# Fetching the second half of the tokens later at the start of a macaron FFN kernel

### Which function is being tuned?

```python
mod = (silu(c) @ w_ada + b_ada).reshape(bsz, 9, D)          # shift, scale, gate x 3
# sandwich(x, y_fn, ...): RMSNorm before and after each sub-layer
h = rms_norm(x, g_pre) * (1.0 + scale) + shift               # FFN 1: mod 0 and 1
y = rms_norm((silu(h @ w_gate1) * (h @ w_up1)) @ w_down1, g_post)
x = x + 0.5 * gate * y                                       # mod 2
# ... the mixer takes mod 3 to 5, FFN 2 takes mod 6 to 8
```

### What was edited?

The transfers of tiles 4 to 7 stand behind weight group 4 in the queue, where they stood behind group 1. Their fronts move from ahead of unit 0 (tiles 4, 5, 6) and unit 1 (tile 7) to hooks 9, 10 and 11; their backs move from hooks 1 to 4 to hooks 11, 12 (two of them) and 13. The root of their norm is taken on GpSimd (`rstd`: add and power) and no longer by Sqrt on ScalarE and a reciprocal on VectorE (`rstd_act`). The six adaLN items, the gate row and the mixer's scale move from hooks 12, 13, 17, 18, 22, 23, 14 and 24 to 15, 16, 19, 20, 24, 25, 17 and 26.

```diff
-    def first_tiles():
-        for t in range(4, 7):
-            front(X[:, t, :], [("X", t)], t - 4, rstd_act)
-
     def hooks_first():
-        def h1():
-            back(0, 4, 0, 6)
-            front(X[:, 7, :], [("X", 7)], 0, rstd_act)
+        def fronts(ts):
+            for t in ts:
+                front(X[:, t, :], [("X", t)], t % 4 % 3)
 
         def gates():
             make_gg(0, 0.5)
             load_gg(0)
-        a = {1: [h1], 2: [lambda: back(0, 5, 1, 6)], 3: [lambda: back(0, 6, 2, 6)], 4: [lambda: back(0, 7, 0, 6)]}
-        for n, i in enumerate((12, 13, 17, 18, 22, 23)):
-            a[i] = [lambda n=n: ada_item(2 + n // 2, n % 2)]
-        a[11] = [lambda: wd_piece(0, 10)]
-        a[14] = [gates]
-        a[24] = [lambda: make_gmod(1)]
+        a = {9: [lambda: fronts((4, 5))], 10: [lambda: fronts((6,))],
+             11: [lambda: wd_piece(0, 10), lambda: back(0, 4, 0, 6), lambda: fronts((7,))],
+             12: [lambda: back(0, 5, 1, 6), lambda: back(0, 6, 2, 6)], 13: [lambda: back(0, 7, 0, 6)]}
+        for n, i in enumerate((15, 16, 19, 20, 24, 25)):
+            a.setdefault(i, []).append(lambda n=n: ada_item(2 + n // 2, n % 2))
+        a[17] = [gates]
+        a[26] = [lambda: make_gmod(1)]
         return a
...
-    ring_after[plans[0][("gu", 0, 1)]] = [lambda: x_first(range(4, TPH))]
+    ring_after[plans[0][("gu", 0, 4)]] = [lambda: x_first(range(4, TPH))]
...
     start_block_evac(0)
-    first_tiles()
     for hf in range(2):
```

### What does the profiler show before the change?

How to read it: one execution, slowest core, us unless ns; L and a number is a source line. 1 busy time by engine, 2 the same in 40 slices (tenths; PEclk the granted TensorE clock), 3 DMA queues, 4 the chain that set the end, 5 groups by cost and what they waited for, 6 DMA issues and landing times.

```text
span 1393.0 us, 21268 instructions; the slowest of 8 cores (1380.8 to 1393.0 us)
## 1 busy us (share of the span) xinstructions
PE 1291.6 (93%) x7661; PEld 631.1 (45%) x7661; DVE 469.6 (34%) x870; ACT 446.0 (32%) x876; POOL 186.6 (13%) x374
## 2 busy tenths in 40 slices
PE   2598999999899999999999999999988899999997
PEld 1244444554445544444444444444544454444443
DVE  2321112453554445221443111243244444522122
ACT  2521111333555553211332111233465555321110
POOL 3000101122111112000321001012011011200000
PEclk9999999999999999999999999999999999999999
DMA  9998957749125338995457564302521332899111
GB/s 174 201 172 146 167 94 120 131 76 167 16 36 119 67 61 134 168 163 141 140 164 167 110 132 82 72 1 46 96 42 31 62 65 58 144 172 168 44 48 60
DMA packets 32094, 148.21 MB, mean 106 GB/s; under 512 B 3274, under 2 KB 8567, under 8 KB 20344
## 3 DMA queue, kind: packets, MB, share of 16 engines
q0 software_dynamic: 26128, 129.64, 52.3%
q1 hardware_dynamic: 5864, 17.22, 3.6%
HBM read 258.36 MB, written 8.40 MB: 192 GB/s over the span
## 4 chain that ended last, share of the span: by engine, by line
PE 84%; DMA 6%; DVE 4%; issue 3%; ACT 2%; POOL 1%; another core or an unknown queue 0%; DVEq 0%; ACTq 0%; POOLq 0%
PE psall L660 20%; PE psall L619 16%; PE psall L622 16%; PE psall L774 9%; PE psall L695 6%; PE psall L984 4%; DMA X<-x 3%; PE psall L709 2%; PE psall L882 2%; PE psall L912 1%; PE psall L877 1%; DMA R<-w_ada 1%; PE psall L650 1%; DMA RING<-w_gu 1%; PE psall L525 1%
## 5 line engine op out<-in xcount | busy, mean ns | idle before, releaser
L660 PE MATMUL psall<-R 128*128 128x512 bf16 x1320 | 288.6, 379 | 0.0
L619 PE MATMUL psall<-HT,RING 128*128 128x512 bf16 x928 | 222.1, 383 | 4.9 <-DMA RING<-w_gu 4.9
L629 DVE TENSOR_TENSOR R<-SG,psall 128x512 bf16<-128x512 f32 x136 | 93.5, 688 | 375.3 <-ACT SG L627 354.3
L622 PE MATMUL psall<-HT,RING 128*128 128x512 bf16 x928 | 219.2, 379 | 0.0
L627 ACT ACTIVATE SG<-psall 128x512 f32<-128x512 f32 x136 | 81.2, 597 | 381.4 <-PE psall L622 381.4
L660 PEld LDWEIGHTS psall<-R 128*128 128x128 bf16 x1320 | 128.3, 98 | 151.3
L774 PE MATMUL psall<-HT,RING 128*128 128x512 bf16 x640 | 147.2, 382 | 4.2 <-ACT HT L510 1.6
L619 PEld LDWEIGHTS psall<-HT,RING 128*128 128x128 bf16 x928 | 90.9, 99 | 114.1 <-issue 8.3
L622 PEld LDWEIGHTS psall<-HT,RING 128*128 128x128 bf16 x928 | 90.9, 98 | 109.8 <-issue 0.5
L569 DVE TENSOR_TENSOR XH<-psall,GG 128x1024 f32<-128x1024 f32 x48 | 58.7, 1223 | 205.5 <-ACT SG L561 188.9
L561 ACT ACTIVATE SG<-psall 128x1024 bf16<-128x1024 f32 x48 | 49.2, 1024 | 237.7 <-PE psall L660 189.1
(11 more groups left out here) (136 smaller groups left out, 1113.7 us busy)
## 6 DMA issues: line engine op xcount, KB each, us to landing
RING<-w_gu POOLq DMA_DIRECT2D x53, 1024.0 KB, 9.3
R<-w_down POOLq DMA_DIRECT2D x44, 512.0 KB, 15.4
R<-w_ada POOLq DMA_DIRECT2D x10, 1024.0 KB, 21.0
RING<-w_in POOLq DMA_DIRECT2D x10, 1024.0 KB, 9.7
RING<-w_ada POOLq DMA_DIRECT2D x8, 1024.0 KB, 9.3
out<-X SPq DMA_DIRECT2D x16, 512.0 KB, 2.7
R<-w_gu POOLq DMA_DIRECT2D x5, 1024.0 KB, 57.0
X<-x POOLq DMA_DIRECT2D x8, 512.0 KB, 28.0
```

Of the source, the lines that this page charges most:

```text
L619: e.matmul(PS[bG][:], lhsT=rb[:, k, jj * 128:(jj + 1) * 128], rhs=HT[:, k, tb * 512:(tb + 1) * 512], start=(k == 0), stop=(k == 7))
L622: ins = e.matmul(PS[bU][:], lhsT=rb[:, k, 256 + jj * 128:256 + (jj + 1) * 128], rhs=HT[:, k, tb * 512:(tb + 1) * 512], start=(k == 0), sto ...
L629: S.op('dve', (lambda e, bU=bU, sgi=sgi, j=j, tb=tb: e.tensor_tensor(out=AT[:, tb, j, :], in0=SG[:, sgi, :], in1=PS[bU][:], op=ALU.mult)), ...
L660: ins = e.matmul(PS[bk][:], lhsT=AT[:, t // 4, j, (t % 4) * 128:(t % 4 + 1) * 128], rhs=WD[:, j, hh * 512:(hh + 1) * 512], start=(j == 0), ...
```

### What were the times without the change?

| what | before |
|---|---|
| time, median of 3 | 1392.88 us (1392.02 to 1393.11) |
| profiled execution's own time | 1394.55 us |
| its span, slowest core | 1393.0 us (cores 1380.8 to 1393.0) |
| TensorE busy over the span | 1291.6 us (93%) |
| TensorE busy from 45.91 to 79.13 us | 26.27 of 33.22 us |
| TensorE busy from 79.13 to 116.64 us | 31.52 of 37.51 us |
| ScalarE busy from 45.91 to 79.13 us | 17.96 of 33.22 us |
| mean busy share of the 16 DMA engines, 79.13 to 116.64 us | full (printed as 1.03) |

### Did it help?

Change in run time: -0.62%.

| what | after |
|---|---|
| time, median of 5 | 1384.60 us (1383.58 to 1386.10) |
| time of the kernel before beside it, median of 5 | 1392.88 us (1392.02 to 1393.74) |
| ratio, with its 95% interval | 0.9938 (0.9927 to 0.9949) |
| profiled execution's own time, its span | 1383.58 us, 1382.0 us (cores 1373.8 to 1382.0) |
| mean span of the eight cores, profiled execution | 1377.9 us (before: 1386.5 us) |

The kernel became faster by 8.3 us, 0.6%. The time is inside the range on record; the gain of about 11 us in the forecast was 2.6 us too large.

A forecast was written before the change was run, and what follows sets the result against it. The prediction held the kernel's start bound by the one DMA queue and TensorE in turn. Tiles 4 to 7 start 15 us sooner, 3.7 come back, about 11 remain: 1392.9 - 11 gives 1382.0 us, range 1378.0 to 1387.5.

The forecast's parts named there:

- the gain of about 11 us in the forecast: At the gate row: 15 us won at the first unit of tiles 4 to 7, of which 3.7 us come back.
- The wait for tile 4 would go: At the start: unit 1 follows unit 0 at once, without the 5.01 us wait for tile 4.
- Weight groups 5 and 6 would each hold TensorE by about a microsecond: Behind the tokens: group 5 lands near 83 us, group 6 near 89 to 90, each holding TensorE a microsecond or so.
- The adaLN items would land at 101.6 and 108.6 us as before: Ahead of the gate row: two adaLN items land at unchanged times, now just before they are asked for.
- Two backs that share PSUM banks would cost about 2 us: Ahead of unit 12: two backs share banks, which costs about 2 us.
- 3.7 us would come back behind unit 14: After the first unit of tiles 4 to 7: 3.7 us return, since two adaLN items and the gate row now follow it.
- The gain at the gate row would reach the end: Behind the gate row: TensorE is nearly always busy and the queue has room, so about 11 us should reach the end.
- The step that was mis-sized is the start of the sum: First unit of tiles 4 to 7: it should start near 101.5 instead of 116.64 us, 15 us sooner.

### Why was the prediction right, and where it was too high?

Two moments are used here, each as the mean of the eight cores in one profiled execution: the start of unit 14, the first of tiles 4 to 7, and of unit 28, the first of weight group 7.

**The main cause.** The kernel gains 8.3 us (ratio 0.9938, 0.9927 to 0.9949) because TensorE no longer stands, in its own fixed order, before work whose data the DMA queue has not brought: the transposes of tile 4 ahead of unit 1 (5.01 us of waiting on the slowest core, and slow matmuls behind it) and the two adaLN items ahead of units 12 and 13 (1.55 and 2.66 us, again with slow matmuls behind). With all else as before and only the adaLN items moved later the ratio was 0.9965: that half is worth 4.9 us. The rest comes with the tokens' part (transfers, fronts and backs of tiles 4 to 7 later, roots on GpSimd), and only on top of it: with the tokens' part made and the adaLN items left at their old hooks the ratio was 1.0020, slower than before, since TensorE then waited 7.0 to 8.2 us ahead of unit 12 for the same item.

**The wait for tile 4 would go: right.** Unit 1 starts right behind unit 0, and the first unit of tiles 4 to 7 starts 12.1 us sooner in the mean of the cores (102.3 for 114.4 us).

**Weight groups 5 and 6 would each hold TensorE by about a microsecond: right for group 5, not for group 6.** Ahead of unit 10, the first of group 5, six of eight cores wait 0.5 to 1.6 us. The profile names the group's DMA on one of them and the norms on ScalarE and VectorE on the others; but in the kernel that unit's matmuls read only the weights and the finished tokens and write the banks of unit 7, and with the transfers of the tokens put back behind group 1, the norms at the same hooks, no core waited there. So the landing of group 5 is the likely cause on all of them. For group 6 no core waited: with a PSUM bank for each of the two backs ahead of unit 12, that unit started at 90.7 to 92.6 us without a wait. With the tokens' transfers put back behind group 1, TensorE waited 2.0 to 4.3 us ahead of unit 4 instead, and the ratio was 0.9957: the place in the queue is worth 3.0 of the 8.4 us at unit 28.

**The adaLN items would land at 101.6 and 108.6 us as before: right for the first.** Left at its old hook, the first was used at 102.12 us, after 7.81 us of waiting. When the second landed no run shows exactly; in the changed kernel it was not waited for.

**Two backs that share PSUM banks would cost about 2 us: right, but short.** They cost 2.56 us on every core, and on five of them the matmuls behind it ran slowly (granted clock 0.51 on the slowest core), up to 1.7 us more. The forecast left that fall out, though the kernel before showed it behind the waits ahead of units 12 and 13.

**3.7 us would come back behind unit 14: right.** From unit 14 to unit 28 the changed kernel takes 55.9 us, the kernel before 52.3 us.

**The gain at the gate row would reach the end: right.** The lead is 8.4 us at unit 28, 8.6 us in the mean span of the cores.

**The step that was mis-sized is the start of the sum.** The forecast took 116.64 us, the start of unit 14 on the slowest core of one execution, as the time to gain on, and set against it 101.5 us, which was reckoned without what only that core had lost: there the second adaLN item was used at 108.64 us, 1.2 us behind the mean of the eight, and the matmuls of unit 13 behind it ran at a granted clock of 0.68, slowly on this core and, less so, on one other. The mean of the eight cores at unit 14 was 114.4 us. That is 2.3 us of the 15 forecast; the fall of the clock behind the two backs, 1.0 us in the mean, is as large as the other 0.8 us (102.3 for 101.5). The slowest core changes from one execution to the next (core 5, 6, 4, 1 and 3 in the five timed ones of the changed kernel), so what only one core has lost should not be counted as won. The two profiled executions show the same thing at the end: their slowest cores are 11.0 us apart (1393.0 and 1382.0 us), as forecast, while the medians of five are 8.3 us apart. By the mean of the cores the sum would have been 114.4 - 101.5 - 3.7 = 9.2 us, against 8.3 measured. That 8.3 is so near 9.2 is partly luck: the fall of the clock was left out, and a wait for group 6 that did not come was counted.

**What the prediction did not price is the roots.** It did not weigh the move of the roots to GpSimd. With them on ScalarE at the new hooks the ratio was 0.9987 and the lead at unit 28 was 1.1 us of the 8.4: without this part the change would have kept about a fifth of its gain by the ratio, two fifths by the medians (1390.6 against 1393.8 us). In the old place the same move of the roots changed nothing up to unit 28. It is no gain that the runs can show by itself but a condition of the new place, where fronts, evictions and Silu of four tiles share ScalarE within five units.

**What stays open.** The exact worth of the wait between the two backs in time: with a bank for each the wait went, but the ratio's interval (0.9797 to 0.9993) is too wide, and 1.1 of the 1.5 us won at unit 14 were given back by unit 28, mostly to a later adaLN item. Why the clock falls behind a wait on some cores and not on others stays open too.

### What carries over to other kernels?

When an engine works through a fixed order and one queue feeds it, put each piece of work behind the moment at which the queue's byte count says its data lands, and do so for all pieces at once: taking away the first wait only moves the engine sooner to the next one, and here the tokens' half of the change by itself was slower than no change, while the adaLN half by itself was worth 4.9 us. Work packed into the last units before a deadline should leave table loads and shared PSUM banks out of its chain, because here four of the six loads and the whole wait for the banks were paid on the engine that sets the time. Size a gain by the mean over the cores, not by the slowest core of one profile.

### What did the runs show of the hardware?

A wait of 2.56 us, in a stretch of 3.61 us with 1.05 us of TensorE work, was followed by a fall of the granted clock from 1.00 to 0.51 on core 5, and by slow matmuls on five cores in all and not on the other three, with the same instructions. The length of the wait alone does not tell: with the tokens' transfers back behind group 1, a wait of 1.98 us was followed by a clock of 0.58 on one core, and one of 3.50 us by 1.00 on another. With the roots of four tiles on ScalarE, two activation table loads of 1.28 us at each of three hooks, and what followed from them, cost 7.3 us at unit 28, though ScalarE had been idle for 2.86 of each 3.45 us a few units earlier.
